# Small products of retention and of the first block moved between the large ones

## The edit

The twelve projections of the first block are taken in another order and into other banks; the step projection is interleaved with the slab at place 3, and the scores of two mixers, two turns and the step sums are issued between the later projections, with their masks, logarithms and maxima on VectorE and ScalarE between the copies. Some gates of the mixers move. In retention the scores of a head are issued between its slabs or the next head's, the first head's product with the values ahead of the last slab; a value slab holds four rows of chunks by 512 columns instead of eight by 256. In both feed-forwards the squares are summed behind the first pair.

```diff
+PROJECT_ORDER = (3, 4, 5, 9, 10, 11, 0, 1, 2, 6, 7, 8)
...
-        self.rstd_final1 = place("rstd_final1", [P, S], at=rc + 1024)
+        self.rstd_final1 = place("rstd_final1", [P, S], at=rb + 12288)
...
-        out += [columns_of(ret_w_in, h * 2 * BW + 2 * D + c * BW) for c in range(2)]
+        out += [columns_of(ret_w_in, h * 2 * BW + 2 * D, 2 * BW)[:, 4 * half:4 * half + 4, :] for half in range(2)]
...
+            if with_steps:
+                step = pe.matmul(k.ps[:, 6, c * NH:(c + 1) * NH], k.xt[:, i, c * P:(c + 1) * P], k.param("w_dt", i * NH, NH),
+                                 start=i == 0, stop=i == KD - 1)
+    if with_steps:
+        step.then_inc(k.sem["steps_projected"], 1)
...
-    return (j + 4) % 6
+    return (4, 5, 0, 1, 2, 3, 4, 3, 4, 3, 4, 3)[j]
...
     for j in range(12):
-        if j >= NRAW:
-            pe.wait_ge(sem["u_copied"], j - NRAW + 1)
+        if j == 3:
+            pe.wait_ge(sem["w_dt_scaled"], 1)
+            pe.wait_ge(sem["x_copied"], 4)
+        if j > 5:
+            last_in_bank = max(i for i in range(j) if u_bank(i) == u_bank(j))
+            pe.wait_ge(sem["u_copied"], last_in_bank + 1)
         if j == 0:
             tensor_first_features(k, pe, u_bank(0), NORM1)
         else:
-            tensor_features(k, pe, u_bank(j))
+            tensor_features(k, pe, u_bank(j), j == 3)
         if j == 2:
             tensor_norm_rows(k, pe, NORM1, 7, k.sq[:, 0, :])
             tensor_norm_features(k, pe, NORM1, 1, k.sq[:, 0, :])
-            pe.wait_ge(sem["w_dt_scaled"], 1)
-            pe.wait_ge(sem["x_copied"], 4)
-            for t in range(TT):
-                for i in range(KD):
-                    mm = pe.matmul(ps[:, 6, t * NH:(t + 1) * NH], k.xt[:, i, t * P:(t + 1) * P],
-                                   k.param("w_dt", i * NH, NH), start=i == 0, stop=i == KD - 1)
-            mm.then_inc(sem["steps_projected"], 1)
+        if j == 5:
+            pe.wait_ge(sem["u_copied"], 5)
+            tensor_sb_scores(k, pe)
+        if j == 6:
+            pe.wait_ge(sem["step_logits"], 1)
+            tensor_turn(k, pe, 6, 10).then_inc(sem["values_turned"], 1)
+        if j == 7:
+            pe.wait_ge(sem["features_root"], 1)
+            pe.wait_ge(sem["rows_root"], 1)
+            pe.wait_ge(sem["u_copied"], 6)
+            tensor_turn(k, pe, 7, 22).then_inc(sem["values_turned"], 1)
+            tensor_step_sums(k, pe)
+        if j == 9:
+            pe.wait_ge(sem["before_ready"], 1)
+            pe.wait_ge(sem["values_copied"], 2)
+            tensor_moba_scores(k, pe)
...
+    sem, ps, u = k.sem, k.ps, k.u
     pe.wait_ge(sem["sb_softplus"], 1)
     for h in range(NH):
         pe.matmul(wide(banks(k, 0), h), k.const("suffix"), wide(k.sb, h), start=True, stop=False)
         pe.matmul(wide(banks(k, 0), h)[:, P:S], k.const("ones"), tail(k.sb, h), start=False, stop=True)
         mm = pe.matmul(tail(banks(k, 0), h), k.const("suffix"), tail(k.sb, h), start=True, stop=True)
     mm.then_inc(sem["sb_summed"], 1)
-    tensor_gate(k, pe, 2)
-    tensor_gate(k, pe, 3)
+    tensor_gate(k, pe, 0)
+    tensor_gate(k, pe, 1)
 
     pe.wait_ge(sem["moba_weights"], 1)
+    pe.wait_ge(sem["u_copied"], 12)
     for h in range(NH):
         for source, target in ((tail(k.zd, h), wide(banks(k, 3), h)[:, 0:P]),
                                (wide(k.zd, h)[:, 0:P], wide(banks(k, 3), h)[:, P:S]),
                                (wide(k.zd, h)[:, P:S], tail(banks(k, 3), h))):
             mm = pe.transpose(target, source, k.const("ident"))
     mm.then_inc(sem["moba_turned"], 1)
+    tensor_gate(k, pe, 2)
     pe.wait_ge(sem["sb_weights"], 1)
     tensor_weighted(k, pe, 0, k.zb, k.vb).then_inc(sem["sb_mixed"], 1)
-    tensor_gate(k, pe, 4)
+    tensor_gate(k, pe, 3)
     pe.wait_ge(sem["moba_copied"], 1)
     tensor_weighted(k, pe, 3, k.pd, k.vd).then_inc(sem["moba_mixed"], 1)
+    tensor_gate(k, pe, 4)
 
...
-    pe.wait_ge(sem["x_added"], 4 * r)
-    tensor_norm_features(k, pe, norm, 1, k.sq[:, 0, :], 3)
+        if j == 0:
+            pe.wait_ge(sem["x_added"], 4 * r)
+            tensor_norm_features(k, pe, norm, 1, k.sq[:, 0, :], 3)
...
+def value_bank(h):
+    return 4 if h else 0
+
+
 def tensor_retention(k, pe):
 
     sem, ps = k.sem, k.ps
+
+    def scores(h):
+        if h == 0:
+            pe.wait_ge(sem["features_root"], 4)
+            pe.wait_ge(sem["rows_root"], 2)
+        elif h > 1:
+            pe.wait_ge(sem["ret_weights"], h - 1)
+        pe.wait_ge(sem["ret_rotated"], 2 * h + 2)
+        for m in range(TT):
+            for c in range(2):
+                mm = pe.matmul(ps[:, 6 + h % 2, m * S:(m + 1) * S], k.ret_k[:, 2 * h + c, m * P:(m + 1) * P],
+                               k.ret_q[:, 2 * h + c, :], start=c == 0, stop=c == 1)
+        mm.then_inc(sem["ret_scored"], 1)
+
+    def values(h):
+        pe.wait_ge(sem["ret_weights"], h + 1)
+        pe.wait_ge(sem["ret_copied"], 2 * h + 2)
+        if h == 1:
+            pe.wait_ge(sem["ret_gated_in"], 2 * NH)
+        for t in range(TT):
+            if h > 1:
+                pe.wait_ge(sem["ret_normed"], 2 * (h - 1) + t + 1)
+            for m in range(TT):
+                mm = pe.matmul(ps[:, value_bank(h) + t, :], k.ret_decay[:, h, m, t * P:(t + 1) * P],
+                               k.ret_v[:, m, h * 2 * BW:(h + 1) * 2 * BW], start=m == 0, stop=m == TT - 1)
+            mm.then_inc(sem["ret_mixed"], 1)
...
-        for c in range(2):
-            if h:
-                pe.wait_ge(sem["ret_copied"], 2 * (h - 1) + c + 1)
+        if h == 1:
+            scores(0)
+        if h:
+            pe.wait_ge(sem["ret_copied"], 2 * h)
+        for half in range(2):
             hi, lo = tensor_slab(k, pe)
-            hi, lo = (a.rearrange("p (k n) -> p k n", k=KD) for a in (hi, lo))
+            hi, lo = (a.rearrange("p (k n) -> p k n", k=4) for a in (hi, lo))
             for t in range(TT):
-                tok, out = slice(t * P, (t + 1) * P), ps[:, 2 + c, t * S:(t + 1) * S]
-                for i in range(KD):
-                    pe.matmul(out, k.ht_hi[:, i, tok], hi[:, i, :], start=i == 0, stop=False)
-                    pe.matmul(out, k.ht_hi[:, i, tok], lo[:, i, :], start=False, stop=False)
-                    mm = pe.matmul(out, k.ht_lo[:, i, tok], hi[:, i, :], start=False, stop=i == KD - 1)
+                tok, out = slice(t * P, (t + 1) * P), ps[:, 2 + t, :]
+                for i in range(4):
+                    x_hi, x_lo = k.ht_hi[:, 4 * half + i, tok], k.ht_lo[:, 4 * half + i, tok]
+                    first, last = half == 0 and i == 0, half == 1 and i == 3
+                    pe.matmul(out, x_hi, hi[:, i, :], start=first, stop=False)
+                    pe.matmul(out, x_hi, lo[:, i, :], start=False, stop=False)
...
             tensor_norm_features(k, pe, MIX0, 0, k.sq_next[:, 0, :])
             tensor_norm_rows(k, pe, MIX0, 6, k.sq_next[:, 0, :])
+        else:
+            scores(h)
         for c in range(2):
             if h:
                 pe.wait_ge(sem["ret_gated_in"], 2 * (h - 1) + c + 1)
...
-            mm.then_inc(sem["ret_mixed"], 1)
+            if h == NH - 1 and c == 0:
+                values(0)
...
+    turn(0)
+    pe.wait_ge(sem["ret_copied"], 2 * NH)
     clear_banks(k, pe, range(4))
-    turn(0)
...
-    scalar_split_to(k, act, 13)
+    scalar_split_to(k, act, 6)
...
+    scalar_split_to(k, act, 9)
+    values(6, k.vb)
     act.wait_ge(sem["sb_masked"], 1)
...
+    scalar_split_to(k, act, 14)
...
-        vector_split_to(k, dve, min(j + 5, 13))
...
+        if j == 6:
...
+            dve.scalar_tensor_tensor(step, dt, -1.0, rate, ALU.mult, ALU.mult).then_inc(sem["steps_ready"], 1)
+            dve.wait_ge(sem["sb_scored"], 1)
+            dve.wait_ge(sem["stage_landed"], 16)
...
+        if j == 8:
+            dve.wait_ge(sem["steps_summed"], 1)
+            dve.tensor_scalar(small[:, 48:56], k.ps[:, 5, 0:8], -1.0, None, ALU.mult).then_inc(sem["before_ready"], 1)
...
+        vector_split_to(k, dve, j + 3)
+        if j == 8:
+            dve.wait_ge(sem["sb_log"], 1)
+            dve.scalar_tensor_tensor(sb[:, :], zb[:, :], 0.0, sb[:, :], ALU.max, ALU.add).then_inc(sem["sb_softplus"], 1)
...
+    def weights(h):
+        dve.wait_ge(sem["ret_scored"], h + 1)
+        dve.wait_ge(sem["ret_decay"], h + 1)
+        dve.scalar_tensor_tensor(k.ret_decay[:, h, :, :], ps[:, 6 + h % 2, :].rearrange("p (m s) -> p m s", m=2), 1.0 / 16,
+                                 k.ret_decay[:, h, :, :], ALU.mult, ALU.mult).then_inc(sem["ret_weights"], 1)
...
-            vector_split_to(k, dve, min(RET + 6 * h + 6 + b, RET_OUT + 2))
+            vector_split_to(k, dve, RET + 6 * h + 3 + b)
+        if h == 2:
+            weights(0)
+            weights(1)
+        vector_split_to(k, dve, RET + 6 * h + 6)
+        if h > 1:
+            weights(h)
         for c in range(2):
             dve.wait_ge(sem["slab_used"], RET + 6 * h + 4 + c + 1)
```

(196 more changed lines are left out.)

88 lines of the change are left out of this document (11 added, 77 removed).

## What the kernel has to compute

```python
u = h @ w_in                                   # first block, after an RMS norm
u_a, u_b, u_c, u_d, u_g = jnp.split(u, IN_SPLITS, axis=-1)
y_a = short_conv_mixer(u_a, conv_a_w)
y_b = stick_breaking_attention(q_b, k_b, v_b)
y_c = mamba2_mixer(u_c, ...)
y_d = moba_attention(q_d, k_d, v_d)
merged = sum of gates[i] * (branches[i] @ w_branch[i])
x = x + merged @ w_o
...
proj = h @ w_in                                # retention, 4 heads, after an RMS norm
q, k, v, g = jnp.split(proj, ...)              # widths 1024, 1024, 2048, 2048
y = retention of rotary(q), rotary(k), v with decays in both directions
return (jax.nn.silu(g) * group_norm(y)) @ w_out
...
h = h + swiglu(rms_norm(h), w_gate, w_up, w_down)      # dense feed-forward
```

## The kernel as it stood

| What | Value |
| --- | --- |
| Time, median of 3 | 1938.79 us (1937.98 to 1940.2) |
| Profiled execution: its own time | 1940.69 us |
| Profiled execution: span of the trace | 1939.4 us |
| Mean granted clock of TensorE | 0.99 |
| TensorE matmul busy | 1903.8 us, 98% |
| VectorE busy | 1463.3 us, 75% |
| ScalarE busy | 1153.6 us, 59% |
| TensorE's share of the chain that ended last | 91% |
| HBM read | 501.01 MB, 259 GB/s over the span |

### Its profile

One profiled execution on the slowest core, in us unless ns is written; L12 is line 12 of the kernel. 1 busy time (PEld: TensorE's weight loads), 2 busy tenths in 40 slices (PEclk: granted clock), 3 DMA queues, 4 the chain that ended last, 5 costly groups with the idle time before them and its releaser, 6 DMA issues.

```text
span 1939.4 us, 26389 instructions
## 1 busy us (share of the span) xinstructions
PE 1903.8 (98%) x11232; PEld 1674.5 (86%) x11232; DVE 1463.3 (75%) x1170; ACT 1153.6 (59%) x945; POOL 23.0 (1%) x19
## 2 busy tenths in 40 slices
PE   9999999999998999999999999999999999999998
PEld 7989998899996988998888888888888888888886
DVE  5585867756656667743688989889898888888986
ACT  4374555535443355433577777777777777777775
POOL 0011000000000000000000000000000000000000
PEclk9999999999999999999899999999999999999999
DMA  8533565555552455552399999999999999999994
GB/s 306 174 106 112 188 198 194 183 187 175 179 191 87 133 192 187 183 177 84 133 370 370 362 348 348 360 374 366 349 346 365 379 362 349 345 366 376 365 357 167
DMA packets 261740, 503.85 MB, mean 260 GB/s; under 512 B 7744, under 2 KB 106176, under 8 KB 261616
## 3 DMA queue, kind: packets, MB, share of 16 engines
q1 hardware_dynamic: 260976, 499.41, 72.5%
q0 software_dynamic: 496, 2.56, 0.4%
q10 hardware_dynamic: 144, 0.12, 0.0%
HBM read 501.01 MB, written 1.05 MB: 259 GB/s over the span
## 4 chain that ended last, share of the span: by engine, by line
PE 91%; DVE 5%; ACT 2%; issue 2%; DMA 0%; SPq 0%; ACTq 0%; DVEq 0%
PE ps L940 10%; PE ps L942 10%; PE ps L941 10%; PE ps L447 8%; PE ps L449 8%; PE ps L448 8%; PE ps L490 6%; PE ps L963 5%; PE ps L962 5%; PE ps L961 5%; PE ps L492 3%; DVE w_lo L1522 2%; PE ps L950 1%; PE ps L507 1%; ACT w_hi L1084 1%
## 5 line engine op out<-in xcount | busy, mean ns | idle before, releaser
L1522 DVE TENSOR_TENSOR w_lo<-raw,w_hi 128x2048 fp32r<-128x2048 f32 x474 | 1084.9, 2293 | 336.2 <-ACT w_hi L1084 334.5
L1084 ACT ACTIVATE w_hi<-raw 128x2048 fp32r<-128x2048 f32 x474 | 907.3, 1916 | 521.7 <-PE ps L449 192.3
L940 PE MATMUL ps<-w_hi,xg_hi 128*128 128x512 f32 x896 | 354.2, 395 | 2.8 <-DVE w_lo L1522 2.8
L942 PE MATMUL ps<-w_hi,xg_lo 128*128 128x512 f32 x896 | 349.5, 390 | 0.0
L941 PE MATMUL ps<-w_lo,xg_hi 128*128 128x512 f32 x896 | 349.1, 390 | 0.0
L447 PE MATMUL ps<-ht,w_hi 128*128 128x256 f32 x768 | 219.1, 285 | 0.0
L448 PE MATMUL ps<-ht,w_hi 128*128 128x256 f32 x768 | 218.2, 284 | 0.0
L449 PE MATMUL ps<-ht,w_lo 128*128 128x256 f32 x768 | 218.2, 284 | 0.0
L490 PE MATMUL ps<-ht,w_hi 128*128 128x512 f32 x576 | 205.3, 400 | 4.8 <-DVE ff_act L1863 4.8
L940 PEld LDWEIGHTS ps<-w_hi,xg_hi 128*128 128x128 f32 x896 | 168.3, 188 | 39.8 <-issue 6.7
L942 PEld LDWEIGHTS ps<-w_hi,xg_lo 128*128 128x128 f32 x896 | 168.2, 188 | 36.0
(11 more groups left out here) (365 smaller groups left out, 2512.3 us busy)
## 6 DMA issues: line engine op xcount, KB each, us to landing
raw<-in_moe_w_gate SPq DMA_DIRECT2D x112, 1024.0 KB, 6.5
raw<-in_moe_w_up SPq DMA_DIRECT2D x112, 1024.0 KB, 7.0
raw<-in_moe_w_down SPq DMA_DIRECT2D x112, 1024.0 KB, 6.5
raw<-in_w_in SPq DMA_DIRECT2D x28, 1024.0 KB, 5.3
raw<-in_ret_w_in SPq DMA_DIRECT2D x24, 1024.0 KB, 5.1
raw<-in_w_gate_up SPq DMA_DIRECT2D x22, 1024.0 KB, 4.9
raw<-in_w_down SPq DMA_DIRECT2D x11, 1024.0 KB, 4.9
raw<-in_dense_w_gate SPq DMA_DIRECT2D x11, 1024.0 KB, 5.1
```

Source lines behind the costliest of these rows:

```text
L940: pe.matmul(k.ps[:, bank, :], x_hi[:, i, own], hi[:, c, :], start=i == 0, stop=False)
L942: mm = pe.matmul(k.ps[:, bank, :], x_lo[:, i, own], hi[:, c, :], start=False, stop=i == KD - 1)
L1084: act.activation(k.hi_slab(n), k.raw_slab(n), ACT.Copy).then_inc(k.sem["split_hi"], 1)
L1522: dve.tensor_tensor(k.lo_slab(n), k.raw_slab(n), k.hi_slab(n).bitcast(F32), ALU.subtract).then_inc(k.sem["split_lo"], 1)
```

## A guess before measuring

TensorE was taken to bound the kernel throughout. Gains of 9.7 + 4.8 + 4.8 + 4 + 2.2 = 25.5 us at best, less 6.5 us for new waits, gave a forecast of 1920 us, between 1911 and 1930.

## Measured

Change in run time: -0.61%.

The changed kernel takes 1929.81 us (median of six executions, 1926.7 to 1933.93), against 1938.42 us for the kernel before (six executions, 1935.56 to 1943.17). The ratio on record is 0.9939, with a 95% interval of 0.9922 to 0.9956: faster by 8.5 to 15.1 us, where 18.8 us was forecast. The two medians alone stand 8.6 us apart, at the lower end of that interval.

A forecast was written before the change was run, and what follows sets the result against it.

The forecast's parts named there:

- the small products: Retention: spread between slabs, they lose most of 10.7 us of waits and low clock; one us left for the last chain, 9.7 us gained.
- the value slabs of retention: Retention: eight slabs go from 48 products of 256 columns to 24 of 512, 5.76 to 5.16 us each, gaining 4.8 us.
- the first block: First block: about 4 of 6.6 us TensorE idle time go, and interleaving the step projection may regain 2.2 us of clock.
- The 6.5 us taken off for new waits: Deduction of 6.5 us: slabs split about three ahead instead of five, later projections alternating two banks, extra VectorE work between copies.
- the feed-forwards' term: Both feed-forwards: summing squares one pair earlier removes TensorE's wait for the first activations, 4.8 us in all.
- TensorE bounds the kernel, so time taken from its queue comes off the end: Whole kernel: TensorE is busy nearly throughout (598.98 of 600 us late in the experts); loads follow slab consumption and move with it.
- the rival of late splits: VectorE and ScalarE split slabs late at some twenty insertions, 1.5 us each, eating 30 us: about 1943 us; chance of slower 0.05.

## Looking back

### Why the forecast had the direction right and the gain too large

The forecast was 1920 us, between 1911 and 1930; measured were 1929.81 us. The main cause of the gain is that TensorE, which bounds the kernel, lost waits and the low clock behind them in both feed-forwards and in retention. Retention took 7.4 us less in the trace, of which the new shape of the value slabs gave 2.4 us. With the squares for the norm alone summed behind the second pair of slabs again, each feed-forward took 3.8 us more in the trace and the kernel 0.27%, about 5 us, more. With the first block put back and the rest kept, the kernel was as fast as the full change (ratio to before 0.9932, interval 0.9906 to 0.9957, against 0.9939). The first block's change alone gave 0.9999 (0.9988 to 1.0011), which is nothing.

That the time lies just inside the range is in part luck. The terms for the small products and the value slabs of retention and for the first block were too large, the last by all of its 6.2 us. The 6.5 us taken off for new waits, and the feed-forwards' term, which was 2.8 us too small, made up for some of it.

- **TensorE bounds the kernel, so time taken from its queue comes off the end: right.** From the trace before to the trace after, the first block took 3.8 us more, the first feed-forward 3.8 us less, retention 7.4 us less, and the rest 6.4 us less, of which 5.4 us lie in the second feed-forward. Nothing was given back in the experts behind it.
- **The feed-forwards, forecast at 4.8 us: too small.** The forecast counted the wait of TensorE for the first activations, 2.4 us in each. But a stretch of 13.7 us behind it ran at a mean clock of 0.88, a mix of 1.2 and 2.4 GHz. Summing the squares one pair earlier removed both, 3.8 us each and 7.6 us in all.
- **The value slabs, forecast at 4.8 us: half.** Each now takes 24 products of 512 columns instead of 48 of 256. The step that failed is the cost of a product of 512 columns, taken as 0.215 us from 600 us over 2790 products of the experts. That mean counts narrower products too, 321 of the 2790. The first two value slabs, before and after:

```profile
467.90:479.40 11.50, 11.50 (x97) 11.50 (x97) 9.62 (x8) 5.18 (x4) 0.00 (x0) 1.00 0.52 165
467.90:478.80 10.90, 10.90 (x50) 1.00 0.48 150
```

Two slabs shrank from 11.5 to 10.9 us, so 48 products of 512 columns take 10.9/48 = 0.227 us each, and eight slabs gain 2.4 us if the others gained as much.
- **The heap of small products in retention, forecast at 9.7 us: about half.** Retention fell by 7.4 us in all, 2.4 of them the value slabs, so 5.0 us came from spreading the heap between the slabs. The forecast left one us for the last chain to the first output slab; TensorE waits 3.9 us for it, and then the clock falls to a mean of 0.81 over 13.5 us. The multiplication by the gate stood in VectorE's queue behind a split (the step that forms the low part of a slab), at 608.86 us although its input was there at about 605. With the gate ahead of the split, retention took 210.12 us in its trace instead of 214.75 (214.0 in three other traces with the wait). With the wait only filled with products of zeros, it took 212.53 us.
- **The first block, forecast at 4 us of idle time and 2.2 us of clock: nothing.** This is the largest error. The clock did rise in the stretch of the step projection, from 0.86 to 1.00 between 33 and 57.6 us. But it fell from 1.00 to 0.82 between 168 and 185 us, behind a wait that grew from 1.2 to 3.1 us, so that its mean over the block was 0.98 before and after. And TensorE's idle time grew from 6.6 to 11.25 us. With the small products between the projections, ScalarE's splits (the rounding of a slab) waited longer for TensorE to be done with an earlier slab. Between 104 and 245 us, before and after (us in total, times, longest):

```profile
ACT w_hi L1084 <- PE ps L449: 6.3, 2, 5.2
ACT w_hi L1134 <- PE ps L451: 51.8, 15, 10.2
```

What stands behind such a split waits too. With the square of the state-space mixer moved ahead of its split, and nothing else, the kernel was about 7 us faster than the changed one (ratio to before 0.9903, interval 0.9887 to 0.9920).
- **The 6.5 us taken off for new waits, and the rival of late splits (1.5 us at each of some twenty insertions): the right mechanism in part.** Splits do hold up what stands behind them, but not at each insertion. Between 16 and 900 us the changed kernel has six waits of TensorE, 14.9 us in all. Two of them, which had been 0.7 and 1.2 us and are now 3.9 and 3.1, were removed one at a time, by moving one operation ahead of a split: the first gave 3.9 to 4.6 us in retention's trace, the second about 7 us of the kernel's time. The reason given, that slabs are split three ahead instead of five, does not carry the term: both kernels have room for only three split slabs (`NSPLIT = 3`), and the change moves only the splits' places in the queue.

ScalarE's queue kept its order: in the changed first block the square began at 167.66 us although VectorE had its input ready at about 163.8, since a split and a copy stood ahead. The Trainium skill, "TensorE: Matmul & The Clock Gate", section "Architectural detail: the array is 16× 32×32, not 1× 128×128", calls the queues of ScalarE and VectorE strictly first in, first out; the trace agrees with it here.

The clock fell behind waits, and stayed at 1.00 over the next 13.5 us when a wait of 3.9 us was filled with products of zeros, down to 0.5 us, in one execution. It did not fall behind every wait. In the first block as changed, TensorE waits 2.4 us once and starts again at about 114.7 us. Between 114 and 121 us the clock was 1.00 in three traces and 0.76 in three others, with the same instructions of TensorE. The Trainium skill, same page, section "What's actually happening", says that "the default state is throttled, and activity releases the throttle"; the filled wait agrees.

Left open: how the gain in retention divides between the value slabs and the spread heap, which no run changed alone; why removing the wait of retention gave 3.9 to 4.6 us in a trace but no clear gain in the kernel's time (ratio 0.9928, interval 0.9911 to 0.9945); whether the changed first block is a little slower or just equal (its end lay at 266.6 to 269.9 us in five traces, at 264.3 and 267.0 in two with the old one), and why executions of the same instructions differ in where the clock falls.

### What to carry to other kernels

When TensorE bounds a kernel, a wait on its queue costs its length and often a stretch of lower clock behind it (2.4 and 1.4 us in the feed-forwards here), so price both. Moving small products between large ones puts the work of the other engines into queues that also hold the splits of the weight slabs, which themselves wait for TensorE: before counting the idle time as gained, look in each queue for what stands ahead of the operation that TensorE will wait for. Take the cost of one product from a stretch that holds only that shape.

### What was not expected of the hardware

In the feed-forwards a wait of 2.4 us was followed by a mean clock of 0.88 over the next 13.7 us, while in the first block a wait of the same length was followed by 1.00 in some executions and by 0.76 in others. Filling a wait with 16 products of zeros took about 1.5 to 2.2 us off retention in one execution, without any earlier data. And two executions with the same instructions in the first block ended it at 264.31 and 267.04 us; the clock fell in different places in them. So a difference of 3 us between two single traces is not yet an effect.
